# A streaming decoder layer on eight cores: rows of weights at another pitch in device memory, other places in the buffer rings, and the last 48 weight chunks sent singly, at most four under way

### What is the reference?

```python
h = rms_norm(x, norm_g)
proj = h @ w_in                                   # 4096 x (2*2048 + 2*2048 + 6*512 + 48 + 2*4096)
pool_u, pool_z, q, nsa_z, kc, vc, ks, vs, kw, vw, nsa_g, merge_g = jnp.split(proj, split_points(), axis=-1)
pool_out = pool_mixer(pool_u, pool_w, pool_scale) * jax.nn.silu(pool_z)
...                                               # compressed, selected and window attention: o
nsa_out = o * jax.nn.silu(nsa_z)
gm = jax.nn.sigmoid(merge_g.reshape(B, T, N_MERGE, D_MODEL) + merge_bias)
y = gm[:, :, 0] * (pool_out @ w_pool_up) + gm[:, :, 1] * (nsa_out @ w_nsa_up)
return x + (y @ w_out)                            # w_out: 4096 x 4096
```

### What does the change do?

Three things are changed.

- Pitch: each row of a weight transfer and of a piece of x now starts at a pitch which, in units of 256 bytes, is 9 modulo 16. The gaps are filled with zeros on the host and not read. A row of 10,240 bytes (40 units) is at a pitch of 41 units, one of 16,384 bytes (64 units) at 73, one of 4,096 bytes (16 units) at 25.
- Ring: the assignment of places keeps a next place for each area, where it kept one for all, and goes to a new area as soon as there is one.
- End: the last 48 chunks are single transfers, behind four pairs (before: 8 chunks in four pairs and then 8 singles, behind transfers of four chunks), and each of them waits until the transfer four before it has landed.

```diff
-FIRST_DEEP, LAST_PAIRS, LAST_ONES = START[B_US[1]], 8, 8
+FIRST_DEEP, LAST_PAIRS, LAST_ONES = START[B_US[1]], 8, 48
+IN_FLIGHT = 4
...
-OFFSET = np.cumsum([0] + [P * w for w in SENT_WIDTH]).tolist()
+UNIT = 64
+def pitch(w):
+    units = -(-w // UNIT)
+    return UNIT * (units + (9 - units) % 16)
+PITCH = [pitch(w) for w in SENT_WIDTH]
+OFFSET = np.cumsum([0] + [P * w for w in PITCH]).tolist()
...
 def ring_of(widths, ends, spans):
-    places, free, at, turn = [], [], 0, 0
+    places, free, here, next_in, known = [], [], 0, {}, 1
     for c, w in enumerate(widths):
+        if len(spans(c)) != known:
+            known = len(spans(c))
+            here = known - 1
         while True:
-            lo, hi = spans(c)[turn % len(spans(c))]
-            at = max(at, lo) if at <= hi else lo
+            lo, hi = spans(c)[here]
+            at = max(next_in.get(here, lo), lo)
             if at + w <= hi:
                 break
-            turn += 1
-            at = spans(c)[turn % len(spans(c))][0]
+            next_in[here] = lo
+            here = (here + 1) % len(spans(c))
+        next_in[here] = at + w
         under = [b for b in range(c) if places[b] < at + w and at < places[b] + widths[b]]
         places.append(at)
         free.append(max([ends[b + 1] for b in under], default=0))
-        at += w
...
-        return rows[OFFSET[m] - start:OFFSET[m + 1] - start].rearrange("(p w) -> p w", p=P)
+        return rows[OFFSET[m] - start:OFFSET[m + 1] - start].rearrange("(p w) -> p w", p=P)[:, 0:SENT_WIDTH[m]]
...
+            x_flat = x[:].rearrange("p k t -> p (k t)")
             def load_x(i):
-                sp.dma_start(x[:, i * XK:(i + 1) * XK, :], x_t[i]).then_inc(x_landed[i], 16)
+                sp.dma_start(x_flat[:, i * XK * T:(i + 1) * XK * T], x_t[i, :, 0:XK * T]).then_inc(x_landed[i], 16)
...
                 if SENT_FREE[m]:
                     sp.wait_ge(weights_free, SENT_FREE[m])
+                if m >= LOCKSTEP_FROM:
+                    sp.wait_ge(*landed(FIRSTS[m - IN_FLIGHT]))
```

More of the change, by code:

```diff
@@ L253 @@
 HI_AT, HI_FREE = ring([split_width(k) for k in CHUNKS], HI_COLS)
-assert all(FIRSTS[m - LANDED + 1] <= SENT_FREE[m] for m in range(LANDED, SENT))
+LOCKSTEP_FROM = SENT - LAST_ONES
+assert all(FIRSTS[m - LANDED + 1] <= SENT_FREE[m] for m in range(LANDED, LOCKSTEP_FROM + IN_FLIGHT))
 LEAVE, TURN, USE_ACT, USE_DVE = 3, 4, 7, 8
@@ L1313, in sent @@
     def sent(m, of):
-        return np.concatenate([of(k) for k in CHUNKS[FIRSTS[m]:FIRSTS[m + 1]]], axis=1).ravel()
+        rows = np.zeros((P, PITCH[m]), np.float32)
+        rows[:, 0:SENT_WIDTH[m]] = np.concatenate([of(k) for k in CHUNKS[FIRSTS[m]:FIRSTS[m + 1]]], axis=1)
+        return rows.ravel()
     weights = np.concatenate([sent(m, chunk) for m in range(OUT_AT)])
@@ L1328 @@
         turned = np.roll(x, HALO - OWN * g, axis=0).T.reshape(X_PIECES, XK, P, T)
-        x_ts.append(np.ascontiguousarray(turned.transpose(0, 2, 1, 3)))
+        rows = np.zeros((X_PIECES, P, pitch(XK * T)), np.float32)
+        rows[:, :, 0:XK * T] = turned.transpose(0, 2, 1, 3).reshape(X_PIECES, P, XK * T)
+        x_ts.append(rows)
     tabs = [tables(g) for g in range(GROUPS)]
```

### Where does the old version spend its time?

One profiled execution on the slowest core, in us unless ns is written; L12 is line 12 of the kernel. 1 busy time (PEld: TensorE's weight loads), 2 busy tenths in 40 slices (PEclk: granted clock), 3 DMA queues, 4 the chain that ended last, 5 costly groups with the idle time before them and its releaser, 6 DMA issues.

```text
span 1292.0 us, 11029 instructions; the slowest of 8 cores (1284.3 to 1292.0 us)
## 1 busy us (share of the span) xinstructions
PE 1143.4 (89%) x4680; PEld 509.9 (39%) x4680; DVE 282.1 (22%) x442; ACT 269.7 (21%) x434; POOL 9.9 (1%) x14
## 2 busy tenths in 40 slices
PE   4999999999999999999999999998998667766676
PEld 1344444444446444444444444465333212211221
DVE  3121112121211232222222222386442000000000
ACT  3312112221221122212222222375532000000000
POOL 0000000000000000000000000000000000000000
PEclk9888888999999999999999999999999898999989
DMA  9999999999999999999999999999999999999996
GB/s 298 337 343 347 332 306 322 340 345 342 340 343 344 338 343 343 343 341 343 344 342 341 344 340 344 343 331 346 344 346 343 342 342 346 345 344 343 344 340 227
DMA packets 45793, 435.16 MB, mean 337 GB/s; under 512 B 5088, under 2 KB 5552, under 8 KB 8112
## 3 DMA queue, kind: packets, MB, share of 16 engines
q1 hardware_dynamic: 45744, 434.45, 98.8%
HBM read 433.91 MB, written 0.52 MB: 336 GB/s over the span
## 4 chain that ended last, share of the span: by engine, by line
DMA 52%; PE 46%; ACT 1%; DVE 0%; issue 0%; SPq 0%; DVEq 0%
DMA raw<-weights 30%; PE ps L1073 24%; PE ps L1089 15%; DMA raw_late<-weights 14%; DMA raw_late<-w_out 6%; PE ps L1041 4%; DMA raw<-w_out 2%; PE ps L1097 1%; PE ps L1026 1%; PE ps L1230 1%; ACT w_hi L538 0%; DVE w_lo L721 0%; PE ps L1118 0%; PE ps L1114 0%; PE ps L1221 0%
## 5 line engine op out<-in xcount | busy, mean ns | idle before, releaser
L1073 PE MATMUL ps<-raw,own 128*64 128x512 f32 x1736 | 446.9, 630 | 41.4 <-DMA raw<-weights 40.3
L721 DVE TENSOR_TENSOR w_lo<-raw,w_hi 128x512 fp32r<-128x512 f32 (+1 forms) x234 | 182.2, 787 | 590.3 <-ACT w_hi L538 589.8
L538 ACT ACTIVATE w_hi<-raw 128x512 fp32r<-128x512 f32 (+1 forms) x234 | 163.0, 706 | 569.4 <-DMA raw<-weights 566.3
L1089 PE MATMUL ps<-w_hi,act 128*128 128x512 f32 x768 | 266.6, 429 | 0.4 <-DVE w_lo L721 0.3
L1089 PEld LDWEIGHTS ps<-w_hi,act 128*128 128x128 f32 x768 | 137.3, 199 | 176.9 <-DVE w_lo L721 91.4
L1073 PEld LDWEIGHTS ps<-raw,own 128*64 128x64 f32 x1736 | 106.0, 139 | 232.8 <-issue 171.3
L1089 PE MATMUL ps<-w_lo,act 128*128 128x512 f32 x384 | 153.4, 399 | 0.0
L1041 PE MATMUL ps<-w_hi,act 128*80 128x512 f32 x256 | 73.8, 410 | 11.8 <-DVE w_lo L721 7.9
L1089 PEld LDWEIGHTS ps<-w_lo,act 128*128 128x128 f32 x384 | 76.1, 198 | 14.5
L1041 PEld LDWEIGHTS ps<-w_hi,act 128*80 128x80 f32 x256 | 36.7, 154 | 49.9 <-issue 15.7
L1073 PE MATMUL ps<-raw,nsa 128*64 128x512 f32 x160 | 39.9, 644 | 18.3 <-DMA raw<-weights 18.3
(11 more groups left out here) (145 smaller groups left out, 468.4 us busy)
## 6 DMA issues: line engine op xcount, KB each, us to landing
raw<-weights SPq DMA_DIRECT2D x192, 1280.0 KB, 19.4
raw<-weights SPq DMA_DIRECT2D x30, 2048.0 KB, 26.5
raw_late<-weights SPq DMA_DIRECT2D x20, 2048.0 KB, 25.2
raw<-weights SPq DMA_DIRECT2D x16, 1072.0 KB, 23.5
raw<-weights SPq DMA_DIRECT2D x16, 1024.0 KB, 18.1
raw_late<-w_out SPq DMA_DIRECT2D x6, 2048.0 KB, 26.7
raw<-w_out SPq DMA_DIRECT2D x6, 2048.0 KB, 27.9
x<-x_t SPq DMA_DIRECT2D x8, 512.0 KB, 19.3
```

The lines of the kernel that those rows point to most:

```text
L538: a.activation(w_hi[:, hi_place(c)], within(raw, raw_late, *split_columns(c)), ACT.Copy).then_inc(hi_done, 1)
L721: v.tensor_tensor(within(w_lo, lo_late, *columns), within(raw, raw_late, *columns), up(w_hi[:, hi_place(c)]), ALU.subtract).then_inc(split ...
L1073: m = mm(ps[bank_rows(n), bank, :], tokens, rows[:, n * BANK:(n + 1) * BANK], start=k.first, stop=k.last)
L1089: m = mm(ps[:, KVBANK + t, :], act[:, t, k.kv_kt, :, half], w, start=(k.kv_kt == 0 and i == 0), stop=(k.kv_kt == KT - 1 and i == 2))
```

### How fast was the old version?

| what | value |
|---|---|
| time before, median of 2 runs | 1290.92 us (1288.51 to 1293.32) |
| time of the profiled execution | 1293.73 us |
| its span on the slowest core (core 0) | 1292.0 us |
| spans of the eight cores | 1284.3 to 1292.0 us |
| PE busy | 1143.4 us, 89% |
| DVE busy, ACT busy | 282.1 us (22%), 269.7 us (21%) |
| read from device memory by that core | 433.91 MB, 336 GB/s over the span |
| chain that ended last | DMA 52%, PE 46%, ACT 1% |

### What happened to the run time?

The kernel needs nearly the same time, 0.44% more.

The changed kernel takes 1297.12 us (median of 11 runs, 1294.23 to 1338.1); the kernel before takes 1291.54 us (median of 10 runs). The ratio is 1.0044, with a 95% interval of 1.0032 to 1.0056: slower by about 5.7 us. The runs at 1319.64 us and above, of either kernel, are disturbed ones and left out of the ratio. The profiled executions lie closer together than the medians do (1293.73 us before, 1294.23 us after), so the two traces are compared stretch by stretch here and not by their totals; the traced execution of the kernel before lies above its median, and that of the changed kernel is the fastest of its 11.

What follows compares the result with a forecast made beforehand. The weight stream through DMA was taken to bound the kernel nearly everywhere; -6 + 1 - 2 = -7 gave about 1284 us, a little less for a chance of more from the pitch: 1283 us, between 1264 and 1291.

Steps and rivals of the forecast that it cites:

- DMA bounds the kernel: Nearly everywhere: the weight stream keeps DMA engines busy in all slices but the last; 433.9 MB at 343 GB/s are 1265 of 1292 us.
- the last 3.56 MB: After 1270 us on core 0: spread evenly at 342 GB/s it takes 10.4 us, ending at 1280.4 instead of 1287.
- the engines that stand idle over the 48 chunks: Over the last 48 single chunks: idle engines may lose part of the gain, 1 us.
- the limit even out the engines: At the end: with at most four single chunks under way bytes spread evenly over the engines, ending some 6 us earlier.
- a new pitch: Over the weight stream: the rate is already the same at pitches 0, 8 and 1.5 modulo 16 units; gain 0 to 3 us.
- the new ring places: Where DMA engines are already fully busy: they take effect there and count for nothing.
- the dip to 306 GB/s near 160 to 220 us: Around 160 to 220 us: it stands on cores whose TensorE was slowed; nothing in the change touches it.
- Its strongest way to a slower time: Last 25 MB: 2 MB under way are too little, rate falls by a third, costing 36 us, giving 1320; slower 0.03.
- -6: Term for the end: bytes spread evenly over the engines, some 6 us earlier.
- +1: Term for engines standing idle over the 48 chunks: 1 us lost.
- -2: Term in the sum for the new pitch, of which 0 to 3 us were expected.

### Why was the prediction wrong?

It forecast 1283 us, 8 us less; the kernel took 5.7 us more. The main cause is the changed end, 48 single chunks with at most four under way: put alone into the kernel before, it cost 0.36% (0.22 to 0.50), about 4.7 us. The new pitch comes second: alone it cost 0.20% (0.01 to 0.39), about 2.6 us.

Within the end, what is shown to cost is the single chunks themselves. With 144 of them in the kernel before and no limit on how many are under way (32 landing semaphores in place of 16), the kernel was 0.55% slower (0.34 to 0.77) at a mean of 328 instead of 339 GB/s, with the DMA engines just as busy. That is 7.3 us for 136 more of them, so by an estimate 2.1 us for the 40 more of the change; with 48 single chunks and no limit 0.24% were measured (-0.01 to 0.48). What the limit of four adds to the whole time is not known, since the intervals with and without it overlap. The traces show what it takes and what it gives: on one chip the rate over the single chunks was 316 GB/s with the limit (old pitch and ring) and 327 without (new ones), and the share of busy DMA engines in the last 26 us of a core, without the last 2, was 0.88 with it and 0.62 without.

- The prediction held that DMA bounds the kernel, and that its rate decides the time. That was right: DMA is 70% of the chain that ended last.
- It moved the last 3.56 MB, sent as single chunks, at 342 GB/s, the rate of the stream, and this is the first step that failed. The rate had been read from transfers with rows of 8.4 to 16 KB; a single chunk has rows of 4 KB. There it does not hold: 326 to 329 GB/s with single chunks against 336 to 338 with transfers of four chunks in the same microseconds of the stream, and all 48 single chunks are slower, not only the last 3.56 MB. The Trainium skill (DMA: Bandwidth & Descriptors, Rules for kernel authors) names 1 MiB or more per DMA for the highest bandwidth; these runs agree: half a MiB has about 3% less than two MiB. Whether the length of a row or the number of transfers does it was not separated.
- It put the engines that stand idle over the 48 chunks at 1 us. This term was mis-sized, and it is the second step that failed: against the trace of the kernel before, transfers lost 5.2 us where the limit sets in (1190 to 1220 us, at a mean DMA share of 0.87) and 3.0 us behind it, together 8.2 us. In the second stretch the engines are not idle (share 1.00), so there it is the lower rate that costs.
- It had the limit even out the engines and take about 6 us off the end. The mechanism is right, and 4.5 us came back behind 1270 us. With the end alone, limited to four, the last stretch was as evenly filled; with the same single chunks and no limit it was not, so it is the limit that does it. But the evening-out is paid for where the limit sets in. By our reading, engines that are ahead stand idle there while the others catch up; single engines were not looked at.
- It expected 0 to 3 us from a new pitch, and 2 us in its sum. That was wrong in sign. The loss shows where a transfer carries two chunks (core 5, 300 to 800 us: 335 against 337 GB/s) and not where it carries four (900 to 1200 us: means of 337.1 to 340.0 GB/s with gaps, 337.4 to 338.6 without). The Trainium skill (DMA: Bandwidth & Descriptors, Latency and other measured facts) tells of slow copies at row pitches that are large powers of two, cured by padding or by laying tiles out contiguously. Here the tiles were contiguous already, with pitches of 16 KB and less, and padding brought nothing: it took 0.2%.
- It let the new ring places count for nothing, since the DMA engines are always busy. That was wrong by 0.18% (0.04 to 0.32), 2.4 us gained. One slice of the rates before, 331 GB/s between 840 and 872 us, already showed the hole; one core had 181 GB/s there for 10 us, while SyncE stood before a place that was not yet free.
- It took the dip to 306 GB/s near 160 to 220 us to be none of the change's matter. That was right. There TensorE of cores 0 and 1 was busy throughout at a granted clock of 0.81 to 0.86; the profiled execution of the changed kernel has 336 GB/s or more on all cores there.
- Its strongest way to a slower time was a limit of four that starves the engines by a third. That did not happen: with four under way the rate was 321.5 GB/s (mean, 1220 to 1270 us), 6% under the kernel before, at a share of 1.00.

In the prediction's own sum, with what was measured in place of each term, -6 becomes -4.5, +1 becomes +8.2, -2 becomes +2.6, and the ring adds -2.4: about +4 us, against 5.7 us. The terms come from different chips and two single traces, so this is no more than an estimate. In shares, the end, the pitch and the ring measured alone add up to 0.36 + 0.20 - 0.18 = 0.38%, against 0.44% (0.32 to 0.56) for all of them together. That the two lie so close is in part luck: pitch and ring measured together cost 0.24% (0.10 to 0.38) and not the 0.02% of their sum, and with these 0.24% the end would be left with 0.20%. So the end's share of the loss lies between 0.20% and 0.36% by the two ways of counting, and why pitch and ring together cost more than apart stays open.

### What carries over to other kernels?

When a stream is bound by DMA, a busy share of 1.00 does not give the rate: read the GB/s beside it for each size of transfer, and do not cut transfers finer than their consumer needs. Holding back the transfers at the end of a long stream did even out the engines here, but the wait was only paid earlier. And a single low number in the rates of a stream that should be flat is a place to look for a buffer that is handed out in the wrong order: the ring places were the one of the three changes that gained.

### What did the runs show of the hardware?

- Transfers of 512 KB in 4 KB rows moved at 328 GB/s a core, those of 2 MB in 16 KB rows at 339 (means, 1100 to 1200 us, eight cores streaming, two chips), both with all 16 engines busy. With four such single transfers under way the rate was 316 GB/s (1240 to 1280 us), without a limit 327 on the same chip (with gaps between the rows) and 328 on another (without gaps).
- Leaving gaps between the rows of a transfer in device memory lowered the rate over 100 to 800 us from 337.2 to about 336 GB/s (ratios of the whole kernel 1.0020 and 1.0022), whether the pitch was 9 or 0 modulo 16 units of 256 bytes. Over 900 to 1200 us, with 16 KB rows and 2 MB a transfer, no loss was seen.
- In the last microseconds of the kernel before (1278:1282) core 4 moved 369 GB/s at a DMA share of 0.93, while core 5 had fallen to 64; over no 100 us of the stream was a core above 345. The Trainium skill (HBM Reference, Specifications (TRN2)) has two cores share a memory domain, at about 358 GB/s each, and a core that streams alone well above that. The 342 GB/s of the stream lies under that share, and a core that goes above it when another falls quiet agrees; that cores 4 and 5 are such a pair no run here shows.
